# A hybrid attention and GLA layer on eight cores: head by parts, later side loads, four more raw places and an earlier last turn

## The diff under test

It has five parts.

1. Head by parts. ScalarE makes the stack copy of unit 0 ahead of its wait for the second part of x's first half. TensorE forms the keys of the first half unit by unit for all four heads (`keys_first`), and one head of the second half (`keys_second(0)`) stands ahead of the row norms' ten products. The fifth of these goes to bank 3 instead of 4. `r_ok` is signalled three small VectorE steps sooner. The rows of x come in four pieces, the smallest first. The parts of unit 5, 6 and 7 are moved: 5 ahead of the norms' products, 6 behind them, and ScalarE's part of unit 7 behind the first head's logarithm.
2. Side loads later. `sections` waits for the last piece of x_tok that is loaded, the other small inputs for all keys products, and g_ffn is loaded in two parts into rb2 and a1T after `vst_ok`.
3. Raw places. Units 57 and 58 take work and kp, so one place each is added to the feed-forward rotation.
4. The last turn stands ahead of down 9: gu 10 first half now comes right behind gu 9, and the order ends turn 9, gu 10 second half, down 8, turn 10, down 9, down 10.
5. x's second half (S_XB) and the log decays' tile big1 (S_LA) are four more raw places until unit 34. Units 18, 19, 31 and 32 go to S_XB, units 23 and 24 to S_LA, the latter after `dec_ok`.

The diff, cut to its core:

```diff
-for _i in range(3, NFF):
+for _i in range(3, NFF - 1):
     FF_ORDER += [("gu", _i, 0), ("turn", _i - 1), ("gu", _i, 1), ("down", _i - 1)]
-FF_ORDER += [("turn", NFF - 1), ("down", NFF - 1)]
+FF_ORDER.pop()
+FF_ORDER += [("gu", NFF - 1, 0), ("turn", NFF - 2), ("gu", NFF - 1, 1), ("down", NFF - 3), ("turn", NFF - 1),
+             ("down", NFF - 2), ("down", NFF - 1)]
...
+    until.update({s: U_RB + 4 for s in (S_XB, S_XB + 1, S_LA, S_LA + 1)})
...
+        if u == U_KV + 7:
+            free = [(S_XB, U_WV + 1), (S_XB + 1, U_WV + 1)] + free
+        if u == U_QA + 8:
+            free = [(S_LA, 0), (S_LA + 1, 0)] + free
...
-    free += [(S_KV, 0), (S_BIG, 0)] + [(S_OUT + i, 0) for i in range(EARLY_RAW)]
+    free += [(S_WORK, 0), (S_KAT, 0), (S_KV, 0), (S_BIG, 0)] + [(S_OUT + i, 0) for i in range(EARLY_RAW)]
...
+                    if RAW_SLOT[u] == S_LA and RAW_AFTER[u] == 0:
+                        sp.wait_ge(dec_ok, 1)
...
-                    if RAW_SLOT[u] == S_KV and u >= U_VB and RAW_AFTER[u] == 0:
+                    if RAW_SLOT[u] == S_WORK and u >= U_VB and RAW_AFTER[u] == 0:
+                        sp.wait_ge(pt_done, 5)
+                    if RAW_SLOT[u] == S_KAT and u >= U_VB and RAW_AFTER[u] == 0:
                         sp.wait_ge(oa_done, 2)
                         sp.wait_ge(side_out, 32)
...
-            pool.wait_ge(xk_in[0], 16)
+            pool.wait_ge(xk_in[3], 16)
+            pool.dma_start(gates[:, 0:3 * PRE], sections).then_inc(sect_in, 16)
+            pool.wait_ge(kb_done, 2 * HEADS_B)
             for dst, src in SMALL_IN:
                 pool.dma_start(dst, src).then_inc(const_in, 16)
...
+            def keys_first():
+
+                for k in range(KC):
+                    if k % 2 == 0:
+                        pe.wait_ge(lo_ready, U_KB + k // 2 + 1)
+                    w = unit(U_KB + k // 2, 2)
+                    for h in range(HEADS_B):
+                        mm = three(ps[:, 4 + h, 0:TH], part(w, k % 2, slice(h * DK, (h + 1) * DK)), x_cols(k, 0, TH),
+                                   k == 0, k == KC - 1)
...
             rank_rows(0)
-            for h in range(HEADS_B):
-                keys_b(h, 0, 4 + h).then_inc(kb_done, 1)
+            keys_first()
             rank_rows(1).then_inc(unit_done, 1)
+            keys_second(0)
...
                 for k in range(KC):
+                    if k == KC // 2 and a == 0:
+                        high_parts(U_KB)
                     if k == 0 or k == KC // 2 and a == 0:
                         act.wait_ge(xt_in[2 * a + 2 * k // KC], 16)
-                        if k:
-                            high_parts(U_KB)
...
             act.wait_ge(nb_ok, 1)
+            high_parts(U_WV + 1)
             act.wait_ge(a1_ok, 3)
             act.activation(rb2[:, 0:512], ps[:, 2, :], ACT.Square)
...
-            high_parts(U_QB + 2)
+            high_parts(U_QB + 1)
...
                 act.activation(th[:, 1, :], th[:, 0, :], ACT.Ln, bias=one[:, :]).then_inc(z_ln, 1)
+                if h == 0:
+                    high_parts(U_QB + 2)
                 act.wait_ge(z_ln, h + 1)
...
-            dve.wait_ge(const_in, CONST_IN)
+            dve.wait_ge(sect_in, 16)
```

More of the change, by code:

```diff
@@ L259, in layer_program @@
         x2, m_, h2 = big1[0:ROWS, 0:D], big3[0:ROWS, 0:D], big3[0:ROWS, D:2 * D]
-        g_ffn, x_own, y_sb = work[0:ROWS, 0:D], big2[0:ROWS, D:2 * D], big2[0:ROWS, D:2 * D]
+        g_ffn = (rb2[0:ROWS, 0:512], a1T[0:ROWS, 0:512])
+        x_own, y_sb = big2[0:ROWS, D:2 * D], big2[0:ROWS, D:2 * D]
         mid = big2[0:ROWS, 0:512].rearrange("p (s n) -> p s n", s=2)
@@ L299, in layer_program @@
         unit_in = [sem(f"unit_in{s}") for s in range(N_RAW)]
-        xt_in, xk_in = ([sem(f"{n}_in{i}") for i in range(3)] for n in ("xt", "xk"))
+        xt_in, xk_in = [sem(f"xt_in{i}") for i in range(3)], [sem(f"xk_in{i}") for i in range(4)]
+        sect_in = sem("sect_in")
         hi_ready, lo_ready, unit_done, dve_step, act_step, set_up = (
@@ L333, in layer_program @@
         SMALL_IN = ((row[:, :], rows),
-                    (gates[:, 0:3 * PRE], sections), (ckT[:, :, :], cache_kt), (cV[:, :], cache_v),
+                    (ckT[:, :, :], cache_kt), (cV[:, :], cache_v),
                     (st0[:, :, :], state), (sth[:, :], state_half))
@@ L384, in _ @@
             sp.dma_start(xb_raw[:, :], x_t[1]).then_inc(xt_in[2], 16)
-            for i in range(2):
-                sp.dma_start(xk_raw[:, 2 * i:2 * i + 2, :],
-                             x_tok[2 * i * P:(2 * i + 2) * P].rearrange("(j p) d -> p j d", p=P)).then_inc(xk_in[i], 16)
-            sp.dma_start(xk_raw[0:NTOK[4], 4, :], x_tok[4 * P:T]).then_inc(xk_in[2], 16)
+            sp.dma_start(xk_raw[0:NTOK[4], 4, :], x_tok[4 * P:T]).then_inc(xk_in[0], 16)
+            sp.dma_start(xk_raw[:, 0:2, :], x_tok[0:2 * P].rearrange("(j p) d -> p j d", p=P)).then_inc(xk_in[1], 16)
+            for j in (2, 3):
+                sp.dma_start(xk_raw[:, j, :], x_tok[j * P:(j + 1) * P]).then_inc(xk_in[j], 16)
             sp.dma_start(cst[:, :], consts).then_inc(cst_in, 16)
@@ L403, in _ @@
             pool.dma_start(new_v, kv[0:ROWS, 0, 256:512]).then_inc(side_out, 16)
-            pool.wait_ge(pt_done, 5)
-            pool.dma_start(g_ffn, gffn).then_inc(gffn_in, 16)
+            pool.wait_ge(vst_ok, 1)
+            for n in range(2):
+                pool.dma_start(g_ffn[n], gffn[:, n * 512:(n + 1) * 512]).then_inc(gffn_in, 16)
             pool.wait_ge(oa_done, 2)
@@ L459, in rank_rows, with keys_second @@
                 return mm
-            def keys_b(h, a, bank):
+            def keys_first():
[6 more added lines that the diff above has]
+                                   k == 0, k == KC - 1)
+                        if k == KC - 1:
+                            mm.then_inc(kb_done, 1)
+            def keys_second(h):
                 ws = [unit(U_KB + i, 2) for i in range(4)]
                 for k in range(KC):
-                    if a == 0 and h == 0 and k % 2 == 0:
-                        pe.wait_ge(lo_ready, U_KB + k // 2 + 1)
-                    mm = three(ps[:, bank, 0:TH], part(ws[k // 2], k % 2, slice(h * DK, (h + 1) * DK)),
-                               x_cols(k, 0, TH, a), k == 0, k == KC - 1)
-                    if a == 1 and h == HEADS_B - 1 and k % 2 and k < KC - 1:
+                    mm = three(ps[:, KB_BANK[h], 0:TH], part(ws[k // 2], k % 2, slice(h * DK, (h + 1) * DK)),
+                               x_cols(k, 0, TH, 1), k == 0, k == KC - 1)
+                    if h == HEADS_B - 1 and k % 2 and k < KC - 1:
                         mm.then_inc(unit_done, 1)
-                return mm
+                mm.then_inc(kb_done, 1)
             def z_of(h):
@@ L491, in _ @@
                 n = NTOK[j]
-                if j == 4:
-                    pe.wait_ge(kb_ok, 1)
-                mm = pe.matmul(ps[:, 2, j * P:j * P + n] if j < 4 else ps[:, 4, TH:TH + n],
+                mm = pe.matmul(ps[:, 2, j * P:j * P + n] if j < 4 else ps[:, 3, TH:TH + n],
                                rc[0:n, j:j + 1].broadcast_to([n, P]), ident[0:n, 0:n], start=True, stop=True)
             mm.then_inc(rbc_done, 1)
-            for h, bank in enumerate(KB_BANK):
-                if h == 1:
+            for h in range(1, HEADS_B):
+                if h < 3:
+                    pe.wait_ge(kb_ok, h)
+                else:
                     pe.wait_ge(rbc_ok, 1)
-                    pe.wait_ge(a1_ok, 3)
-                if h >= 2:
-                    pe.wait_ge(kb_ok, h - 1)
-                mm = keys_b(h, 1, bank)
-                mm.then_inc(kb_done, 1)
+                keys_second(h)
                 if h == 1:
@@ L799, in _ @@
             x_high(1)
-            for j in (0, 1, 3, 4):
+            for j, i in ((4, 0), (0, 1), (1, 1), (3, 3)):
                 n = NTOK[j]
-                if j in (0, 3, 4):
-                    act.wait_ge(xk_in[j // 2], 16)
+                act.wait_ge(xk_in[i], 16)
                 scratch = (big3, big2, big1)[j // 2][0:n, (j % 2) * D:(j % 2 + 1) * D]
@@ L1113, in _ @@
             dve.wait_ge(a1_ok, 1)
+            low_parts(U_WV + 1)
             dve.wait_ge(rbc_done, 1)
-            for a, b, r in ((0, 4 * P, ps[0:STACK, 2, :]), (4 * P, T, ps[0:STACK, 4, TH:TH + T - 4 * P])):
+            for a, b, r in ((0, 4 * P, ps[0:STACK, 2, :]), (4 * P, T, ps[0:STACK, 3, TH:TH + T - 4 * P])):
                 dve.tensor_tensor(a1T[:, a:b], a1T[:, a:b], r, ALU.mult).then_inc(a1_ok, 1)
@@ L1346, in second_half @@
                 dve.wait_ge(x2_ok, n + 1)
-                dve.tensor_tensor(h2[:, c], x2[:, c], g_ffn[:, c], ALU.mult).then_inc(h2_ok, 1)
+                dve.tensor_tensor(h2[:, c], x2[:, c], g_ffn[n], ALU.mult).then_inc(h2_ok, 1)
             second_half(0)
```

29 lines of the change are left out of this document (16 added, 13 removed).

## The computation

```python
h = _rmsnorm(x, g_mix)
qa, ka, va, qb, kb, vb, rb, a1, ga, gb = split(h @ w_in)
oa = attention over a window of two past chunks and the own one, with sinks and ALiBi   # qa, ka, va
z  = a1 @ w_a2 + b_a;  log_a = log_sigmoid(z) / 16          # forget gate, rank 16
ob = _gla(qb * DK_B ** -0.5, kb, vb, log_a, state)          # gated linear attention
m  = sigmoid(ga) * oa + sigmoid(gb) * rmsnorm(ob) * silu(rb)
x  = x + m @ w_out
x  = x + (silu(hf @ w_gate) * (hf @ w_up)) @ w_down         # hf = _rmsnorm(x, g_ffn)
```

## Baseline

| | us |
|---|---|
| median of 3 runs (280.02 to 280.49) | 280.19 |
| the profiled execution | 280.28 |
| its span on the slowest core (core 7) | 278.4 |
| spans of the eight cores | 276.3 to 278.4 |
| TensorE busy | 258.8 (93%) |
| VectorE busy | 232.5 (84%) |
| ScalarE busy | 203.5 (73%) |
| moved by DMA | 74.91 MB |

### Profiler output for the unedited kernel

The page is one execution under the profiler, slowest core; times in us unless marked ns, Lnnn a source line. Parts: engine busy times, 40 slices in busy tenths (PEclk is TensorE's granted clock), DMA queues, the critical chain, the costliest instruction groups (busy, mean ns, idle before and its releaser), DMA issues.

```text
span 278.4 us, 4064 instructions; the slowest of 8 cores (276.3 to 278.4 us)
## 1 busy us (share of the span) xinstructions
PE 258.8 (93%) x1470; PEld 187.5 (67%) x1470; DVE 232.5 (84%) x355; ACT 203.5 (73%) x316; POOL 11.7 (4%) x25
## 2 busy tenths in 40 slices
PE   0399999999999899999999999999999999999994
PEld 0389999867666578667889985654666566566552
DVE  2566747999999989999728589999999999999982
ACT  1748569988969898979436469678777887787850
POOL 0004000000000100000132000010000000000000
PEclk9999999999999999999999999999999999999999
DMA  6999997755798992699960999999999999999901
GB/s 128 320 327 332 332 340 241 234 162 190 211 320 244 320 314 87 205 301 313 355 209 5 262 310 336 340 345 330 341 315 338 323 337 345 334 315 343 302 13 42
DMA packets 21244, 74.91 MB, mean 269 GB/s; under 512 B 2878, under 2 KB 3168, under 8 KB 21096
## 3 DMA queue, kind: packets, MB, share of 16 engines
q1 hardware_dynamic: 20080, 71.91, 80.2%
q0 software_dynamic: 1120, 2.72, 3.0%
q10 hardware_dynamic: 24, 0.02, 0.0%
HBM read 73.94 MB, written 0.55 MB: 268 GB/s over the span
## 4 chain that ended last, share of the span: by engine, by line
PE 61%; DVE 15%; DMA 12%; ACT 5%; SPq 4%; issue 2%; DVEq 0%; ACTq 0%
PE ps L426 20%; PE ps L427 18%; PE ps L428 18%; DMA w_raw<-w_units 12%; DVE w_lo L1037 5%; SPq L373 2%; DVE big L1147 2%; ACT work L913 1%; ACT w_hi L773 1%; DVE big L1139 1%; DVE work L1241 1%; DVE xa_lo L1037 1%; DVE sm L1250 1%; PE ps L614 1%; PE ps L613 1%
## 5 line engine op out<-in xcount | busy, mean ns | idle before, releaser
L1037 DVE TENSOR_TENSOR w_lo<-w_raw,w_hi 128x1024 fp32r<-128x1024 f32 x66 | 78.1, 1217 | 12.4 <-ACT w_hi L773 12.2
L773 ACT ACTIVATE w_hi<-w_raw 128x1024 fp32r<-128x1024 f32 x66 | 67.2, 1050 | 9.8 <-DMA w_raw<-w_units 6.9
L426 PE MATMUL ps<-w_hi,xa_hi 128*68 128x512 f32 (+2 forms) x120 | 44.5, 371 | 2.0 <-DVE w_lo L1037 1.5
L428 PE MATMUL ps<-w_hi,xa_lo 128*68 128x512 f32 (+2 forms) x120 | 43.5, 362 | 0.0
L426 PE MATMUL ps<-w_hi,glaq_r 128*68 128x512 f32 x96 | 38.2, 398 | 1.4 <-DVE glaq_r L1371 0.7
L428 PE MATMUL ps<-w_hi,glaq_r 128*68 128x512 f32 x96 | 37.7, 393 | 0.0
L427 PE MATMUL ps<-w_lo,xa_hi 128*68 128x512 f32 (+2 forms) x92 | 33.9, 369 | 0.0
L427 PE MATMUL ps<-w_lo,glaq_r 128*68 128x512 f32 x70 | 27.5, 393 | 0.0
L426 PEld LDWEIGHTS ps<-w_hi,xa_hi 128*68 128x68 f32 (+1 forms) x120 | 17.2, 143 | 10.7 <-DVE w_lo L1037 2.4
L428 PEld LDWEIGHTS ps<-w_hi,xa_lo 128*68 128x68 f32 (+1 forms) x120 | 17.1, 143 | 7.6
L426 PEld LDWEIGHTS ps<-w_hi,glaq_r 128*68 128x68 f32 x96 | 13.2, 138 | 10.6 <-issue 1.6
(11 more groups left out here) (327 smaller groups left out, 627.1 us busy)
## 6 DMA issues: line engine op xcount, KB each, us to landing
w_raw<-w_units SPq DMA_DIRECT2D x79, 512.0 KB, 9.5
xk_raw<-w_units SPq DMA_DIRECT2D x13, 512.0 KB, 10.5
xb_raw<-w_units SPq DMA_DIRECT2D x8, 512.0 KB, 10.5
xa_raw<-w_units SPq DMA_DIRECT2D x8, 512.0 KB, 11.0
qAT<-w_units SPq DMA_DIRECT2D x7, 512.0 KB, 10.1
kv<-w_units SPq DMA_DIRECT2D x6, 512.0 KB, 12.0
xk_raw<-x_tok SPq DMA_DIRECT2D x2, 1024.0 KB, 17.6
xa_raw<-x_t SPq DMA_DIRECT2D x2, 544.0 KB, 7.6
```

The source lines that it names most:

```text
L426: pe.matmul(out, left[0], right[0], start=first, stop=False)
L428: return pe.matmul(out, left[1], right[0], start=False, stop=last)
L773: act.activation(high_part(u), raw_part(u), ACT.Copy).then_inc(hi_ready, 1)
L1037: dve.tensor_tensor(low_part(u), raw_part(u), high_part(u).bitcast(F32), ALU.subtract)\
```

## Forecast, written ahead of the run

TensorE, busy 93%, bounds it, VectorE's forget-gate chain pacing 43 to 93 us. Core 7 gains 2.1 + 0.6 + 0.7 = 3.4, core 5 2.0, slowest span falls 3.0 to 3.1: 280.28 - 3.1 - 0.09 = 277.1 us, range 276.2 to 278.6.

## Timing with the edit

Run time went down by 1.0%.

The changed kernel takes **277.19 us** in the median of four runs (276.63 to 277.74), the kernel before 280.11 in the runs beside it: ratio 0.9897, 95% interval 0.9881 to 0.9913. The profiled execution took 277.1 us, and its slowest core is core 4 with a span of 275.2, so 1.9 us lie around the span.

What follows compares the result with a forecast made beforehand.

Steps and rivals of the forecast that it cites:

- Start: Core 7's head: stack copy ahead of the wait for x, first matmul at 10.85 instead of 11.76, keys at 14.65.
- Spacing: Core 7's first keys: 0.65 us lost to slow matmuls, second rank product at 27.5 against 29.29, 1.8 earlier (1.3 to 2.4).
- Norms, ten products, gate: TensorE after the second rank product: ten products start at 32.55, first gate product at 37.05, 2.2 us earlier.
- Give-back: ScalarE's unit 7 copy between heads 0 and 1 returns 0.85 us (0 to 1.0), leaving 2.1 earlier at unit 9.
- Raw slots: Units 25 to 34 issued some 4 us sooner cover ScalarE's transfer wait; core 7 gains 0.59 at unit 29 (0 to 0.6).
- Side loads: Later loads in the head: sections land at 38 to 39, needed at 40.3; units 5 to 7 are brought forward.
- Final turn: End of the feed-forward: 12 down projection matmuls fill TensorE's last wait, 0.7 us (0.2 if the last unit's residue is awaited).
- Which core: Slowest core after the change: core 5 gains 2.0 us to span 275.4, core 7 gains 3.4 to 275.0.
- Sections: Rival in the head: sections land late; no change, about 280, chance 0.05; slower, 281.7 if landing at 46, chance 0.04.
- the head did what it said: Opposite rival: something else sets VectorE's chain start at 43.25, so the head's gain fails; 278.9 us, chance 0.04.
- Transfers bound the feed-forward: Rival in the feed-forward: transfers gain nothing and half of TensorE's 3.1 us is given back; 278.6 us, chance 0.05.

Runs made afterwards that it cites:

- the last version: Changed kernel plus nine constant-data matmuls ahead of the first rank product, six more before the first keys, and unit 7's copy ahead of the second keys' reading: ratio 0.9885.
- the head alone: Changed kernel's head and later side loads, with the old order of the last FFN steps and without the six raw slots: ratio 0.9972 at low clock, 0.9902 at full clock.
- nine matmuls ahead: Changed kernel plus nine matmuls of constant data on TensorE ahead of the first rank product: ratio 0.9856.

## Afterwards

### Why the prediction came out as it did

The time, 277.1 against 277.19, was right, but not each step that led to it, and on the single cores errors of both signs met. Core 7 was to have a span of 275.0 and has 274.0, core 5 was to have 275.4 and has 273.7, and a core that the sum doesn't treat came out at 275.2. So the mechanism of the head and the turn holds, but the agreement to 0.1 us is in good part luck.

**Start.** Core 7's first matmul was forecast at 10.85 and came at 11.09; there the stack copy stood at 9.98 and named no wait, as said; x's first part had come 0.35 us later than in the execution before (8.32 against 7.97). The keys were forecast at 14.65 and came at 14.62.

**Spacing.** Here the prediction failed. It let the rise to the closer spacing keep 5.3 us behind the first matmul and charged 0.65 for slow keys. On core 7 the rise came after 3.3 and no key was slow: second rank product at 26.79, which is the 26.85 that the prediction gave for that case, not 27.5. On cores 1 and 4 it came after 8.6 and 9.3, which the range for this term didn't hold. That the distance scatters could have been read before: over the eight cores of the kernel before it was 3.0 to 5.5 us, and the prediction took that of one core. The Trainium skill (TensorE: Matmul & The Clock Gate, Part 1), cited in the prediction, has the moment of the rise not tied to the kernel's start; these distances of 2.8 to 9.3 us on eight cores agree. The half microsecond of scatter that the same part states they don't bear out, and here the measurement decides.

**Norms, ten products, gate.** 26.79 to 31.81 is 5.02 (forecast 5.05), and the first gate product at 36.25 is 3.0 earlier than before, not 2.2, by the 0.7 won above.

**Give-back.** Unit 7's copy between the heads was to cost 0.85 by unit 9. On core 7 it cost 0.80 (13.93 to 14.74), and moving it away in the last version won 0.49 of that, at a price of 0.10 ahead of it.

**Raw slots.** The 0.59 at unit 29 of core 7 came (34.93 forecast as 34.92), but for the most part not from the slots: with the head alone all eight cores take 34.9 as well. Nor was it core 7's own: in the kernel before, cores 1, 3 and 6 took 35.3 to 35.7. What remains open is whether the later side loads or the earlier head let unit 25 land in time. The prediction had read a transfer's wait and credited only the part of the change that adds slots. What the slots do remove is an irregular loss of up to 1.5 us on single cores at units 29 or 41, and it can strike core 7 too (1.0 us at unit 29 without them); the prediction didn't see it.

**Side loads.** They were costed as cover, with units 5 to 7 brought forward as a by-product. They are worth more: with early side loads all 3.5 us of the mean are gone, though these were 2 us earlier than in the kernel before, and 0.8 of it is TensorE's clock. The prediction didn't see that its own new order puts unit 5 on the chain.

**Final turn.** 0.7 forecast, 0.83 measured.

**Which core.** Core 5 was to be the slowest with 275.4. It took 273.7, as its first decay row came 3.3 earlier, not 1.8. Some 1.0 of that is chance: ScalarE had x's first part at 7.64 here and at 8.64 in the profiled execution of the kernel before. The slowest was core 4, with 276.3 the fastest before. That a core of about 275.3 would remain was right in size, wrong in cause: it is not one that gains little from the stack copy, but one that starts early and stays long at the wide spacing. In six runs of the changed kernel beside each other the slowest core was five different ones.

**Rivals.** Sections held up nothing (1.3 us of cover on core 7; forecast 1 to 2), and the head did what it said. Transfers bound the feed-forward on no core in the two profiles of the changed kernel, but on core 3 of the head alone (2.8 us) and of the one with the stack copy back (1.6); the prediction had that case as a rival with 0.05.

### What to carry to other kernels

A reordering and the transfers that it now leans on are one change: cost the new order again with the old transfer times, since a load that was cover may have moved onto the chain. On many cores, look at the spread of a step over the cores and not at the slowest core alone; the slowest after the change may be one for which the step came too early. And read a wait that goes away against a run without the part that you credit for it.

### What the runs showed that I had not expected

An earlier start of TensorE can end later. In the four profiles at full clock that keep the new head's order and its later side loads (the changed kernel twice, the head alone, and without x's slots: 32 cores), on eight cores 0.9 us or more lay between the start of the rank product's last matmul and that of the first keys. Six of these kept the 0.227 us spacing up to 8.4 to 11.9 us behind the first matmul; on the other two, and on the 24 without such a gap, the 0.125 us spacing came after 2.8 to 5.8. With the stack copy back behind the wait for x no core had such a gap, and the rise came after 3.0 to 6.0 on all eight. With the side loads early and with the keys head by head there are five more such cores, of which two kept it (8.4 and 8.9). What decides isn't settled. The granted clock reads 1.00 in these stretches at either spacing, so ahead of the first rise it is the distance between matmul rows that has to be read. A fall behind that rise does show in it: 0.50 on core 2 with nine matmuls ahead, 0.51 on core 0 with the side loads early.
